# State passes with one product of the state per step over two units, and a head norm by token tiles

**Profile.** How to read it: one execution, slowest core, us unless ns; L and a number is a source line. 1 busy time by engine, 2 the same in 40 slices (tenths; PEclk the granted TensorE clock), 3 DMA queues, 4 the chain that set the end, 5 groups by cost and what they waited for, 6 DMA issues and landing times. The chain is left out here.

```text
span 2984.0 us, 40618 instructions
## 1 busy us (share of the span) xinstructions
PE 2859.1 (96%) x17223; PEld 2428.1 (81%) x17223; DVE 1532.9 (51%) x2116; ACT 921.9 (31%) x1236; POOL 318.0 (11%) x418
## 2 busy tenths in 40 slices
PE   6999999999996999899989999999999999999998
PEld 5878888878776999788877788888888888888787
DVE  4556647997682444577743441334334434434732
ACT  4674443124421212344434321411111111111321
POOL 0000110000005666000012001100000000000200
PEclk8999999999997999999999999999999999999999
DMA  6136975226657664211045531111111111110221
GB/s 200 58 90 173 242 212 165 89 64 200 154 166 227 186 182 120 77 36 36 19 143 204 187 124 52 36 36 36 43 36 36 36 42 36 36 39 32 62 55 51
DMA packets 304499, 299.64 MB, mean 100 GB/s; under 512 B 53478, under 2 KB 258864, under 8 KB 303552
## 3 DMA queue, kind: packets, MB, share of 16 engines
q1 hardware_dynamic: 297824, 261.47, 29.5%
q0 software_dynamic: 6496, 35.59, 3.4%
HBM read 205.67 MB, written 84.79 MB: 97 GB/s over the span
## 5 line engine op out<-in xcount | busy, mean ns | idle before, releaser
L176 ACT ACTIVATE w_hi<-w_stage 128x1024 fp32r<-128x1024 f32 x149 | 157.2, 1056 | 951.3 <-PE psum L1695 929.3
L1695 PE MATMUL psum<-x_hi,w_hi 128*128 128x512 f32 (+1 forms) x1536 | 387.1, 360 | 7.8 <-issue 4.7
L1695 PE MATMUL psum<-x_lo,w_hi 128*128 128x512 f32 (+1 forms) x1536 | 384.1, 358 | 0.0
L1695 PE MATMUL psum<-x_hi,w_lo 128*128 128x512 f32 (+1 forms) x1536 | 383.1, 358 | 0.0
L714 PE MATMUL psum<-u_hi,w_hi 128*128 128x512 f32 (+1 forms) x1272 | 341.6, 377 | 18.6 <-DVE w_lo L185 11.1
L1978 DVE TENSOR_TENSOR tail_h<-tail_h,psum 128x1280 f32<-128x1280 f32 x136 | 202.0, 1486 | 248.8 <-PE psum L1695 248.7
L714 PE MATMUL psum<-u_lo,w_hi 128*128 128x512 f32 (+1 forms) x1272 | 319.0, 359 | 0.0
L714 PE MATMUL psum<-u_hi,w_lo 128*128 128x512 f32 (+1 forms) x1272 | 318.1, 358 | 0.0
L1695 PEld LDWEIGHTS psum<-x_hi,w_hi 128*128 128x128 f32 x1536 | 256.6, 188 | 54.3 <-issue 8.1
L1695 PEld LDWEIGHTS psum<-x_lo,w_hi 128*128 128x128 f32 x1536 | 256.0, 188 | 45.7
L1695 PEld LDWEIGHTS psum<-x_hi,w_lo 128*128 128x128 f32 x1536 | 255.4, 188 | 45.5
(11 more groups left out here) (230 smaller groups left out, 3894.7 us busy)
## 6 DMA issues: line engine op xcount, KB each, us to landing
w_stage<-in_w_in_dram SPq DMA_DIRECT2D x53, 512.0 KB, 5.2
w_stage<-in_w_up_dram SPq DMA_DIRECT2D x32, 512.0 KB, 4.2
w_stage<-in_w_down_dram SPq DMA_DIRECT2D x32, 512.0 KB, 3.6
dc_rows<-rows_gc_beta SPq DMA_DIRECT2D x40, 256.0 KB, 6.0
gates<-pj_out SPq DMA_DIRECT2D x16, 640.0 KB, 4.2
at_q_in<-at_qk SPq DMA_DIRECT2D x8, 1280.0 KB, 5.8
dn_o<-st_ob SPq DMA_DIRECT2D x80, 128.0 KB, 2.1
tail_g<-gates SPq DMA_DIRECT2D x16, 640.0 KB, 5.9
```

What stands on the lines that cost most here:

```text
L176: e.activation(self.hi[:, J % 2, :] if out is None else out, src, ACT.Copy).then_inc(self.high_done, 1)
L1695: ins = e.matmul(acc_chunk(core, t % 2, c), wt[:, k, cols], x(k)[:, n0:n1], start=(k == 0 and n == 0), stop=(k == n_k - 1 and n == 2))
```

**Timings so far.**

| What | Value |
|---|---|
| Time, median of 3 runs | 2984.56 us (2984.12 to 2986.53) |
| Profiled execution | 2985.77 us, span 2984.0 us |
| Mean granted clock of TensorE | 0.983 of full |
| PE busy | 2859.1 us (96%), 17223 matmul instructions |
| DVE, ACT, POOL busy | 1532.9, 921.9, 318.0 us |
| First and last state product (line 1148) | 913.4 and 1216.6 us |
| HBM traffic | 205.67 MB read, 84.79 MB written |

**Reference program.**

```python
def step(state, inp):
    qd_i, aqk_i, u_i, w_i, kd_i, gl_i = inp
    v_new = u_i - jnp.einsum("bhck,bhkv->bhcv", w_i, state)
    o = jnp.einsum("bhck,bhkv->bhcv", qd_i, state) + jnp.einsum("bhcs,bhsv->bhcv", aqk_i, v_new)
    state = state * jnp.exp(gl_i)[..., None, None] + jnp.einsum("bhck,bhcv->bhkv", kd_i, v_new)
    return state, o
...
o_dn = rms_norm(o_fwd + o_bwd, dn_out_norm) * jax.nn.silu(
    dn_z.reshape(bsz, n, DN_V_HEADS, DN_DV).astype(jnp.float32))
y_dn = o_dn.reshape(bsz, n, DN_Z_W).astype(h.dtype) @ w_dn_branch
```

**Patch.** In the state passes, w and the scaled queries of a step lie side by side in one tile (`qw`), so that one 128x128 product with the state (`from_state`) gives w's rows in one half of the partitions and the state's part of the output in the other half. The solved values (`u_b` times `vb`) are a product of their own, 128x128, made with w's rows one unit ahead, copied by ScalarE, and added by VectorE to the state's part. The output is accumulated with tokens on partitions and channels along the row. TensorE does step 0 of unit n and step 1 of unit n-1 together, one kind of product after another. Outputs are stored by token rows, in four transfers per unit.

In the tail's first stage, the head norm goes by 10 tiles of 128 tokens with all 8 heads: the sums over channels are a VectorE reduction, the root covers 8 columns, and TensorE turns each scaled tile in two parts of four transposes, between the matmul groups of the branch tiles. ScalarE loads one function table for logarithm and exponential. The last gated head is read back by a transfer, as the other seven are.

```diff
+        own_d = lambda d: slice(2 * d, 2 * d + 2)
+        by_chain = lambda bank: bank.rearrange("p (c t) -> p c t", c=4)
+        ps_w, ps_u = by_chain(core.ps[0]), by_chain(core.ps[5])
+        values = [by_chain(core.ps[i]) for i in (1, 2, 7)]
+
+        def ps_vo(n, step):
+
+            turn = 2 * n + 2 if step else max(2 * n - 1, 0)
+            return values[turn % 3]
...
                     for d in range(2):
-                        i = tile_at(it, d)
-                        e.dma_start(dst[d, 2 * g:2 * g + 2, :, i * P:(i + 1) * P].rearrange("h p t -> p h t"),
-                                    ob[:, n % OUTS, 2 * d:2 * d + 2, :]).then_inc(stored[n % OUTS], 16)
+                        for h in range(2):
+                            row = tile_at(it, d) * P + CH * h
+                            e.dma_start(dst[d, row:row + CH, 2 * g * P:(2 * g + 2) * P],
+                                        ob[half(1 - h), n % OUTS, own_d(d), :].rearrange("p h v -> p (h v)")).then_inc(stored[n % OUTS], 16)
...
+                def from_state(n, step):
+                    g = n % QKH
+                    values_free(n, step)
                     e.wait_ge(S.w_out, n + 1)
-                    if n >= 1:
-                        e.wait_ge(vnew_ready[step], n)
                     if step == 1:
                         e.wait_ge(updated[0], n + 1)
                     elif n >= QKH:
                         e.wait_ge(updated[1], n - QKH + 1)
-                    for c in (0, 2, 1, 3):
-                        d, hd = divmod(c, 2)
-                        h = half(half_at(step, d))
-                        e.matmul(ps_vn[step][h, hd, :], u_b[it % DEPTH][:, d, 2 * g + hd, h], vb[:, n % RING, c, :], start=True, stop=False)
-                        ins = e.matmul(ps_vn[step][h, hd, :], nw[:, n % RING, c, h], state[:, g, c, :], start=False, stop=True)
+                    for c in range(4):
+                        ins = e.matmul(ps_vo(n, step)[:, c, :], qw[:, n % RING, c, half_at(step, c // 2), :], state[:, g, c, :],
+                                       start=(c == 0), stop=False, skip_group_check=True)
                     ins.then_inc(vn_full[step], 1)
...
-                def from_state(n, step):
-                    it, g = divmod(n, QKH)
-                    if n >= 1:
-                        e.wait_ge(o_out[step], n)
-                        e.wait_ge(updated[step], n)
-                    for c in range(4):
-                        d, hd = divmod(c, 2)
-                        e.matmul(ps_o[step][d][:, hd, :], state[:, g, c, :], qd[:, n % RING, c, half(half_at(step, d))],
-                                 start=(hd == 0), stop=False, skip_group_check=True)
-
-                def from_values(n, step):
-                    it, g = divmod(n, QKH)
+                def to_state(n, step):
                     e.wait_ge(vnew_ready[step], n + 1)
+                    if step == 1:
+                        e.wait_ge(updated[0], n + 1)
+                    elif n >= 1:
+                        e.wait_ge(updated[0], n)
+                    if n - 1 + step >= 1:
+                        e.wait_ge(updated[1], n - 1 + step)
                     for hd in range(2):
                         for d in range(2):
                             h = half(half_at(step, d))
-                            e.matmul(ps_o[step][d][:, hd, :], vnew[h, step, hd, :], aqk[it % DEPTH][h, d, 2 * g + hd, :], start=False, stop=True, skip_group_check=True)
+                            ins = e.matmul(ps_s[step][d][:, hd, :], kd[h, n % RING, 2 * d + hd, :], vnew[h, step, hd, :], start=True, stop=True)
+                    ins.then_inc(s_full[step], 1)
+
+                def to_output(n, step):
+                    it, g = divmod(n, QKH)
+                    for hd in range(2):
                         for d in range(2):
-                            h = half(half_at(step, d))
-                            ins = e.matmul(ps_s[step][d][:, hd, :], kd[h, n % RING, 2 * d + hd, :], vnew[h, step, hd, :], start=False, stop=True, skip_group_check=True)
-                    ins.then_inc(s_full[step], 1)
+                            i = half_at(step, d)
+                            ins = e.matmul(ps_vo(n, step)[half(1 - i), 2 * d + hd, :], aqk[it % DEPTH][half(i), d, 2 * g + hd, :], vnew[half(i), step, hd, :],
+                                           start=False, stop=True, skip_group_check=True)
+                    ins.then_inc(o_full[step], 1)
...
+                    if n >= 1:
+                        e.wait_ge(S.u_out, n)
+                    for c in range(4):
+                        d, hd = divmod(c, 2)
+                        ins = e.matmul(ps_u[:, c, :], u_b[it % DEPTH][:, d, 2 * g + hd, :], vb[:, n % 2, c, :], start=True, stop=True)
+                    ins.then_inc(S.u_full, 1)
...
                 for n in range(UNITS + 1):
                     if n < UNITS:
-                        new_values(n, 0)
+                        from_state(n, 0)
+                    if n >= 1:
+                        from_state(n - 1, 1)
                     if n + 1 < UNITS:
                         w_rows(n + 1)
                     if n < UNITS:
-                        from_state(n, 0)
-                        from_values(n, 0)
+                        to_state(n, 0)
                     if n >= 1:
-                        new_values(n - 1, 1)
-                        from_state(n - 1, 1)
-                        from_values(n - 1, 1)
+                        to_state(n - 1, 1)
+                    if n < UNITS:
+                        to_output(n, 0)
+                    if n >= 1:
+                        to_output(n - 1, 1)
...
                 def take_values(n, step):
                     e.wait_ge(vn_full[step], n + 1)
+                    if step == 0:
+                        e.wait_ge(S.u_out, n + 1)
                     if n >= 1:
-                        e.wait_ge(s_full[step], n)
-                    e.tensor_copy(vnew[:, step], ps_vn[step]).then_inc(vnew_ready[step], 1)
+                        e.wait_ge(o_full[step], n)
+                    for d in range(2):
+                        h = half(half_at(step, d))
+                        ins = e.tensor_tensor(vnew[h, step], ps_vo(n, step)[h, own_d(d), :], us[h, n % RING, own_d(d), :], ALU.add)
+                    ins.then_inc(vnew_ready[step], 1)
...
-                    e.activation(nw[:, n % RING], ps_w, ACT.Copy).then_inc(S.w_out, 1)
+                    out = qw[:, n % RING].rearrange("p c b (q t) -> p c (b q) t", t=CH)[:, :, 0:4:3, :]
+                    e.activation(out, ps_w.rearrange("p c (h t) -> p c h t", t=CH), ACT.Copy).then_inc(S.w_out, 1)
+
+                def u_out(n):
+                    e.wait_ge(S.u_full, n + 1)
+                    if n >= RING:
+                        e.wait_ge(vnew_ready[1], n - RING + 1)
+                    e.activation(us[:, n % RING], ps_u, ACT.Copy).then_inc(S.u_out, 1)
...
                 def output(n, step):
-                    e.wait_ge(updated[step], n + 1)
+                    e.wait_ge(o_full[step], n + 1)
                     if step == 0 and n >= OUTS:
-                        e.wait_ge(stored[n % OUTS], 32 * (n // OUTS))
+                        e.wait_ge(stored[n % OUTS], 64 * (n // OUTS))
                     for d in range(2):
-                        ins = e.activation(ob[:, n % OUTS, 2 * d:2 * d + 2, half(half_at(step, d))], ps_o[step][d], ACT.Copy)
+                        h = half(1 - half_at(step, d))
+                        ins = e.activation(ob[h, n % OUTS, own_d(d), :], ps_vo(n, step)[h, own_d(d), :], ACT.Copy)
                     ins.then_inc(o_out[step], 1)
...
-                        e.tensor_tensor(vb[:, n % RING, own, :], v[z][:, d, 2 * g:2 * g + 2, :], col(1), ALU.mult)
+                        e.tensor_tensor(vb[:, n % 2, own, :], v[z][:, d, 2 * g:2 * g + 2, :], col(1), ALU.mult)
                         e.tensor_tensor(kd[:, n % RING, own, :], keys, col(3), ALU.mult)
-                        ins = e.tensor_tensor(qd[:, n % RING, own, :], qT[z][:, d, g:g + 1, :].to_broadcast([P, 2, P]),
+                        qd = qw[:, n % RING, own].rearrange("p c b t -> p c (b t)")[:, :, CH:CH + P]
+                        ins = e.tensor_tensor(qd, qT[z][:, d, g:g + 1, :].to_broadcast([P, 2, P]),
                                               decay[z][:, d, 2 * g:2 * g + 2, :], ALU.mult)
...
                     if i == KT - 1:
-                        for k in range(KT - 1):
-                            e.wait_ge(S.x_used, k + 1)
-                            e.wait_ge(S.o_stored, 16 * k + 16)
+                        for p in range(2):
+                            e.wait_ge(o_stored[p], 16 * (NT // 2))
+                        for k in range(KT):
+                            if k < KT - 1:
+                                e.wait_ge(S.x_used, k + 1)
+                            else:
+                                acc_is_full(e, tile_attn(KT - 1))
```

(206 more changed lines are left out.)

56 lines of the change are left out of this document (8 added, 48 removed).

**Forecast.** TensorE was taken to bound both changed stages: about 50 us less in the state passes, 5 to 10 us given back to stores, about 19 us less in the tail; some 62, shaded to 58, giving 2927 us, 8 in 10 between 2905 and 2955.

**Effect.** The edit saved 0.83% of the run time.

The changed kernel takes 2959.97 us (median of 4 runs, 2958.9 to 2962.11), the kernel before 2984.97 us beside it: a ratio of 0.9917, with a 95% interval from 0.9899 to 0.9934. It is faster by 0.8%, or 25 us, where 58 were forecast.

The account below looks back on a forecast made before the run.

Parts of the forecast that it names:

- the allowance for stores: State passes: output stores queue behind loads and a faster stage leaves less time, giving back 5 to 10 us.
- slots of eight full instructions of TensorE: State passes: seven slots per unit become six at about 0.9 us each, so 7.29 us becomes 5.9 to 6.1.
- would stay behind TensorE: State passes: VectorE and GpSimd do not become the bound, though GpSimd's eight operations come near 5.1 us per unit.
- The expected 50 us per 40 units: State passes: shorter units of 5.9 to 6.1 us save about 50 us over 40 units, before the stores' deduction.
- The tail: Tail: sums with ones removed, less transposes and read-back, plus fewer table loads, about 19 us less.
- Ten sets of eight transposes: Tail's first stage: 80 transposes of 0.11 us cost 9 us, some 12 us with the changes of shape.
- the sums with ones and their wait: Tail's first stage: 3.9 us per tile, including the wait for ScalarE, eight times, 31 us to be saved.
- The late read-back of the gated heads: Tail: the read-back of gated heads starts later and may cost 3 us.
- The two later roots: Tail: fewer table loads at two later roots give 3 us.
- The way to be slower: State passes and tail: waits of about 1 us more per unit than saved, late transposes; near 3,000 us, slower 0.05.
- The closer coupling of values banks, ScalarE and VectorE: State passes: with stores, holds outputs up so each unit waits about 1 us more than it saves.
- GpSimd's short-row transfers in the tail: Tail: many short-row transfers make the transposes late by 20 us, part of the strongest way to be slower.

**Why the prediction was wrong.**

**The cause of the outcome.** The state passes lost to waits for output stores what they gained by shorter units. Output stores are issued by SyncE behind bursts of 14 input loads. The change made the units shorter and the stores twice as many, and three output buffers, which had just covered the delay, no longer do. ScalarE cannot copy outputs into a buffer that still waits for its store, and TensorE cannot use a bank of values again before ScalarE has copied the outputs in it. With the stores issued by ScalarE instead, and so on a queue of their own, the kernel took 2893.5 us in place of 2960.0, and the state passes 234.5 us in place of 301.2. Those 66.7 us are what the waits cost: 49.8 us in which TensorE stood still, and some 17 us more. Of these, 12.7 us lie in the eight units right behind a wait, which took 6.84 to 8.17 us in place of 5.88; behind one of them the granted clock was 0.63 over 8 us. The other 4 us are not traced further.

**The step that failed** is the allowance for stores. The prediction saw that ScalarE already waited 35.5 us for stores before, that they queue behind loads, and that a faster stage leaves less time, and then took off "5 to 10 us" from the 50 us that shorter units would give. Set against the kernel before, the term was some 55 us: 40 units shorter by 1.43 us (7.29 to 5.86) are 57 us, and the state passes came out 2.0 us shorter. (It is less than the 66.7 us because the kernel before already spent some 12 us beyond 40 undisturbed units, 303.2 us against 291.6, around the one long wait at its first loads.) The mechanism was right, the size was not. Three things were not worked out:

- How little room there was, and how the delay would grow. From the end of a unit's copies to the release of their buffer, across a burst of loads, the kernel before took 11.4 us, with 10.9 us of room: it stood at the edge already, and ScalarE's late copies cost TensorE 7.9 us in all, 7.2 of them once, at the first loads. The changed kernel took 16.0 us, with 10.3 us of room. So the room shrank by only 0.6 us, and the delay grew by 4.6: a unit's copies ended 3.5 us after the burst had begun in place of 6.4 us, and so stood behind more of it, and the burst itself took 12.9 us to the first store in place of 11.3 (one burst of each trace). An allowance read from the transfers as a whole cannot show this; it is a matter of one deadline.
- The change doubles the number of stores, four of 64 KB per unit in place of two of 128 KB. Away from the bursts the four held SyncE for 2.4 us per unit, the two for 0.9. With two again (and the halves of each tile exchanged in the output), the release took 12.6 us and the kernel 2925.3 us, so about half of the 66.5 us, 34.7 us, is theirs. The prediction said nothing of them.
- The price of a wait of 5 us is more than 5 us, through the clock: 1.0 to 2.3 us more in the unit behind it.

That it is the place in the order and not the amount moved was shown twice more, with the stores still issued by SyncE: with the same loads spread over the units the kernel took 2910.0 us, with a fourth output buffer 2910.8 us. Of the waits of TensorE that are left in these two, 14.5 and 14.9 us, the one at the first loads is 14.1 and 8.4.

**What was right.** The prediction counted a unit in slots of eight full instructions of TensorE, with half products side by side counted as half: seven slots before, six after, and 5.9 to 6.1 us per unit. Measured were 5.88 us, and 5.86 over the whole stage once the stores were out of the way. The slots are there too: with the stores on ScalarE a unit of 5.88 us is 1.89 us for the two state products, then 0.89, 0.99, 1.09 and 1.02 us. That VectorE and GpSimd (5.1 us of operations per unit) would stay behind TensorE held as well. The expected 50 us per 40 units came out as 57. With the waits gone the stage is 68.7 us shorter than before (303.2 to 234.5), but some 12 us of that are the waits that the kernel before had at its first loads, which the prediction did not count on.

**The tail** gave 25.2 us where 19 were forecast. Ten sets of eight transposes cost 0.87 us each, 8.7 us in all, where 12 had been allowed; the sums with ones and their wait, 3.9 us for each of eight tiles, went. The late read-back of the gated heads cost a wait of 2.8 us, where 3 were allowed. The two later roots, where ScalarE loads fewer function tables, gave 1.5 us at the first and 3.0 us from there to the end, where 3 in all had been put.

**The way to be slower** that the prediction named, outputs held up by stores, was the thing that happened, but at the size of the whole gain of the state passes and not beyond it. The closer coupling of values banks, ScalarE and VectorE, named beside it, cost nothing visible: with the stores out of the way TensorE was busy in 30.00 of 30 us. GpSimd's short-row transfers in the tail, the other half of that way, were feared to make the transposes 20 us late; the transposes waited 2.0 us once, for VectorE. The last short-row store of gated heads, 6.2 us, stands in the chain that ended in the wait of 2.8 us.

**Who issues a transfer, and in how many pieces.** A burst of 14 loads held SyncE for 11.3 to 12.9 us before the next store could be issued, and with the stores issued by ScalarE the kernel was 66.5 us shorter. The Trainium skill's page "DMA: Bandwidth & Descriptors", section "Issuing engines are not separate DMA queues", says that starting transfers from several engines saves only the sequencer's time to start them, usually small beside the transfer. In this stage that time was not small: a store landed a median of 2.1 us after its issue. That all transfers run on the same engines, as the section also says, no run here tests. The same page, section "Rules for kernel authors", advises one transfer of 128 partitions in place of two to disjoint halves; the run with two stores of 128 partitions per unit in place of four of 64 agrees, by 35 us.

**What to carry to other kernels.**

When a stage gets faster, work out for each ring of buffers the time from the last write of a buffer to its next use in the new pace, and set against it the longest row of issues that can stand ahead of its transfer in the issuing engine's program, counting transfers and not only bytes; a mean share of busy transfers hides this. Mix large prefetches with the stores in small parts, or give the stores an issuing engine of their own. A profile in which an engine off the critical path already waits for stores names the place to look first.

**What the runs showed of the hardware.**

A store behind a whole burst of loads took 3.07 us to issue where the median of its like was 0.6, and a load of `u_b` took about 1.4 us at the end of the burst (5.74 us for four) but 0.62 us when the loads were spread: in these runs the time to issue a transfer depended on what had been issued just before it.

After a wait of TensorE of 5.04 us the granted clock was 0.63 on the mean of the next 8 us, between the levels of 1.2 and 2.4 GHz. The Trainium skill describes such waits for data followed by work at the lower level in "TensorE: Matmul & The Clock Gate", section "HAM oscillation — how this bites in real kernels"; the trace agrees, in every one of the windows of 30 us between 965 and 1145 us, whose granted clock was 0.89 after the change and 1.00 before it. With two stores per unit TensorE's waits behind the first were shorter, 13.0 us in eight pieces in place of 34.6, and the granted clock was 1.00 in four of these six windows and 0.94 in two.
